# MoE block outputs stored plainly by slot from ScalarE's queue, pair rows gathered by slot at the end

## The edit

`ybuf` is indexed by slot and has 1920 rows. After each block ScalarE waits for `yo` and stores it with a plain DMA whose address comes from the block number; the index copy, the index table and the scatter on GpSimd are gone. At the end GpSimd waits for the stores and issues six indirect DMAs of 128 rows x 4 KB, one for each token tile and choice, that read `ybuf` by slot number. In layer 0 SyncE also writes zeros over the whole of `ybuf` once, after the loads of the output projection, and ScalarE waits for that before its first store. The routing arithmetic on VectorE loses the steps that served the scatter's row numbers. Declarations of semaphores and small buffers are cut from the diff.

```diff
@@ -39,6 +39,7 @@
 NBX = NB + 2
+YROWS = -(-NBX * BLK // P) * P
 RING = 6
@@ -174,11 +173,11 @@
         (btab,) = overlay([("btab", [P, HEADS * BM * GRID_W], F32)])
-        yo, xs, xg, sg, hp, hm, _, mst, mbias = overlay([
+        yo, xs, xg, sg, hp, hm, _, mst, mbias, zrow = overlay([
             ("yo", [P, WD], F32), ("xs", [P, KD, BLK], F32), ("xg", [P, WD], F32),
             ("sg", [P, FW], F32), ("hp", [P, FW], F32), ("hm", [P, G, BLK], F32),
             ("small_gap", [P, 3136 - (WD + KD * BLK + WD + 3 * FW)], F32), ("mst", [P, 2, 512], F32),
-            ("mbias", [G, 2, 512], F32)])
+            ("mbias", [G, 2, 512], F32), ("zrow", [P, 512], F32)])
         sb("small_region", [P, 6144])
@@ -206,7 +205,7 @@
 
-        ybuf = nc.dram_tensor("ybuf", (TOPK * NT * P + BLK, D), F32).ap()
+        ybuf = nc.dram_tensor("ybuf", (YROWS, D), F32).ap()
         bpad = nc.dram_tensor("bpad", (2, HEADS * BM, BREP, P), F32).ap()
@@ -352,6 +352,9 @@
                 if l == 0:
+                    sp.wait_ge(zero_rdy, 1)
+                    sp.dma_start(ybuf.rearrange("(p a) (h d) -> p (a h) d", p=P, d=512),
+                                 zrow[:, :].unsqueeze(1).to_broadcast([P, 2 * YROWS // P, 512])).then_inc(y_zero, 16)
                     for k in range(KD):
@@ -388,7 +391,6 @@
                 n_load = table(sp, T_NLD, BUFS + 1, NE)
-                n_blk = table(sp, T_NBLK, 24, NB)
                 n_all = table(sp, T_NALL, 24, NB + BUFS - 1)
@@ -403,11 +405,6 @@
 
-                wait_apart(sp, sp_steps, y_wr[l], n_blk * 16)
-                for t in range(NT):
-                    sp.dma_start(ypair[:, 2 * t:2 * t + 2, :],
-                                 ybuf[0:2 * NT * P, :].rearrange("(s t p) d -> p t s d", s=TOPK, p=P)[:, t])\
-                        .then_inc(yg_ld[l][t], 16)
             for t in range(NT):
@@ -418,6 +415,7 @@
 
+            pool.memset(zrow[:, :], 0.0).then_inc(zero_rdy, 1)
             for hf in range(2):
@@ -543,17 +541,6 @@
 
-                def store(b):
-
-                    wait_apart(pool, pool_steps, yo_rdy[l], b + 2)
-                    pool.tensor_copy(idy[:, :], rowi[:, bass.ds(b, 1)] if not isinstance(b, int) else rowi[:, b:b + 1])\
-                        .then_inc(idy_rdy[l], 1)
-                    wait_apart(pool, pool_steps, idy_rdy[l], b + 1)
-                    pool.indirect_dma_start(out=ybuf.rearrange("r (j w) -> (r j) w", j=G),
-                                            out_offset=bass.IndirectOffsetOnAxis(ap=idy[:, 0:1], axis=0),
-                                            in_=yo[:, :], in_offset=None,
-                                            bounds_check=G * (TOPK * NT * P + 1) - 1, oob_is_err=False).then_inc(y_wr[l], 16)
-
                 def next_gather(b):
@@ -564,15 +551,23 @@
                 next_gather(1)
-                store(0)
                 with pool.Fori(1, n_blk) as b:
                     next_gather(b + 1)
-                    store(b)
 
                 if l == 0:
                     load_affine(l, 1)
                 wait_apart(pool, pool_steps, gath[l], n_blk * 16 + 32)
                 wait_apart(pool, pool_steps, y_wr[l], n_blk * 16)
+                n_load = table(pool, T_NLD, BUFS + 1, NE)
+                for s in range(RING):
+                    wait_apart(pool, pool_steps, moe_land[l][s], n_load * 16)
+                for t in range(NT):
+                    for k in range(TOPK):
+                        at = TOPK * t + k
+                        pool.indirect_dma_start(out=ypair[:, at, :], out_offset=None, in_=ybuf,
+                                                in_offset=bass.IndirectOffsetOnAxis(ap=sloti[:, at:at + 1], axis=0),
+                                                bounds_check=YROWS - 1, oob_is_err=False)\
+                            .then_inc(yg_ld[l][t], 16)
                 if l == 0:
@@ -730,6 +725,8 @@
                 n_blk = table(act, T_NBLK, 24, NB)
+                if l == 0:
+                    act.wait_ge(y_zero, 16)
 
@@ -740,6 +737,10 @@
 
+                    act.wait_ge(yo_rdy[l], b + 2)
+                    dst = ybuf.rearrange("(b t) (j w) -> b j t w", t=BLK, j=G)[bass.ds(b, 1) if not isinstance(b, int) else slice(b, b + 1)]
+                    act.dma_start(dst.rearrange("o j t w -> (o j) t w"), yo[:, :]).then_inc(y_wr[l], 16)
+
                 body(0)
@@ -748,7 +749,7 @@
                 for t in range(NT):
-                    act.wait_ge(yg_ld[l][t], 16)
+                    act.wait_ge(yg_ld[l][t], 16 * TOPK)
                     act.activation(ysum[:, t, :], ypair[:, 2 * t, :], ACT.Copy, scale=gatew[:, 0, t:t + 1]).then_inc(y_half[l], 1)
@@ -1466,7 +1467,7 @@
                     v.tensor_scalar(rowf.rearrange("p (t k) -> p t k", k=TOPK)[:, :, k], cst[:, C_TOK:C_TOK + NT],
-                                    1.0 + k * NT * P, None, ALU.add)
+                                    1.0, None, ALU.add)
                 dve.drain()
@@ -1474,18 +1475,13 @@
                 dve.wait_ge(rt_pe[l], 5)
-                val, empty, half, tok = (rt[:, 3600 + i * NBX:3600 + (i + 1) * NBX] for i in range(4))
+                val, empty, tok = (rt[:, 3600 + i * NBX:3600 + (i + 1) * NBX] for i in range(3))
                 chain(v.tensor_scalar(val, ps[:, 1, 0:NBX], -1.0, None, ALU.add))
 
-                v.tensor_scalar(empty, val, 0.0, None, ALU.is_lt)
-                chain(v.tensor_scalar(half, val, float(NT * P), -float(NT * P), ALU.is_ge, ALU.mult))
-                chain(v.tensor_tensor(tok, val, half, ALU.add))
-                chain(v.scalar_tensor_tensor(tok, empty, cst[:, C_SKIP:C_SKIP + 1], tok, ALU.mult, ALU.add))
+                chain(v.tensor_scalar(empty, val, 0.0, None, ALU.is_lt))
+                chain(v.scalar_tensor_tensor(tok, empty, cst[:, C_SKIP:C_SKIP + 1], val, ALU.mult, ALU.add))
                 chain(v.tensor_scalar(tok, tok, 0.0, float(G), ALU.max, ALU.mult))
                 v.tensor_scalar(toki[:, :], tok, cst[:, C_PIECE:C_PIECE + 1], None, ALU.add).then_inc(tok_rdy[l], 1)
-                chain(v.scalar_tensor_tensor(half, empty, cst[:, C_SPARE:C_SPARE + 1], val, ALU.mult, ALU.add))
-                v.tensor_scalar(rowi[:, :], half, float(G), cst[:, C_PIECE:C_PIECE + 1], ALU.mult, ALU.add)
-
                 count, trips, spare, more = (one_row(a, 1) for a in (2045, 2046, 2047, 2048))
```

More of the change, by code:

```diff
@@ L159, in backbone_kernel @@
         sloti = sb("sloti", [P, 2 * NT], I32)
-        rowi = sb("rowi", [P, NBX], I32)
-        idy = sb("idy", [P, 1], I32)
         toki = sb("toki", [P, NBX], I32)
@@ L244, in backbone_kernel @@
         gu_used, dn_used = sem2("gu_used"), sem2("dn_used")
-        idx_rdy, idy_rdy, gath = sem2("idx_rdy"), sem2("idy_rdy"), sem2("gath")
+        idx_rdy, gath = sem2("idx_rdy"), sem2("gath")
+        zero_rdy, y_zero = sem("zero_rdy"), sem("y_zero")
         xs_rdy, hp_rdy, ht_done, sg_rdy, hm_rdy = sem2("xs_rdy"), sem2("hp_rdy"), sem2("ht_done"), sem2("sg_rdy"), sem2("hm_rdy")
```

## What the kernel has to compute

```python
def one_block(args):                       # one block of token rows of one expert
    tok, e, w = args
    xb = xt[tok]
    hb = jax.nn.silu(xb @ w_gate[e]) * (xb @ w_up[e])
    return (hb @ w_down[e]) * w[:, None].astype(h.dtype)
out = lax.map(one_block, (tok_buf.reshape(n_blocks, MOE_BLOCK), blk_e, w_buf.reshape(n_blocks, MOE_BLOCK)))
y = jnp.zeros_like(xt).at[tok_buf].add(out.reshape(-1, D))
```

## Baseline

| what | before |
|---|---|
| time, median of 3 | 1420.31 us |
| profiled execution: its time, its span | 1422.74 us, 1420.6 us |
| busy share PE / DVE / ACT / POOL | 76% / 28% / 13% / 18% |
| chain that ended last: DMA / PE / issue / DVE | 42% / 31% / 11% / 10% |
| of it `ring<-in_w_down_dram`, `ring<-in_w_up_dram` | 21%, 10% |
| of it `ybuf<-yo,idy`, `xg<-xmod,idx` | 5%, 3% |
| L552 scatters of `yo`: count, mean on GpSimd | 73, 1029 ns |
| L541 gathers to `xg`: count, mean on GpSimd | 77, 1050 ns |
| GB/s in the slices of 35.5 us, 320 to 711 us | 269 415 283 387 414 414 413 413 415 416 411 |
| GB/s in the slices from 213 to 320 us | 68 60 36 |

### Its profile

How to read it: one execution, slowest core, us unless ns; L and a number is a source line. 1 busy time by engine, 2 the same in 40 slices (tenths; PEclk the granted TensorE clock), 3 DMA queues, 4 the chain that set the end, 5 groups by cost and what they waited for, 6 DMA issues and landing times.

```text
span 1420.6 us, 26863 instructions
## 1 busy us (share of the span) xinstructions
PE 1083.1 (76%) x9857; PEld 565.1 (40%) x9858; DVE 401.5 (28%) x955; ACT 180.4 (13%) x485; POOL 254.3 (18%) x450
## 2 busy tenths in 40 slices
PE   5899998797677777657557999899838557778781
PEld 1333345444344444323223444565434323444440
DVE  0120217768311111101034002565861001111117
ACT  0110026300000000000012000552000000000000
POOL 2000002201133333212112010000023212333330
PEclk9999998898699999878787999899859977999996
DMA  9866891117979999999975993201089999989922
GB/s 370 302 241 257 338 363 68 60 36 269 415 283 387 414 414 413 413 415 416 411 266 119 119 149 116 74 1 60 36 328 413 412 415 416 413 347 372 414 109 109
DMA packets 85411, 389.73 MB, mean 274 GB/s; under 512 B 17612, under 2 KB 18124, under 8 KB 57720
## 3 DMA queue, kind: packets, MB, share of 16 engines
q1 hardware_dynamic: 63136, 349.77, 63.6%
q0 software_dynamic: 15200, 36.74, 9.1%
q10 hardware_dynamic: 7032, 2.68, 0.7%
HBM read 379.66 MB, written 17.44 MB: 280 GB/s over the span
## 4 chain that ended last, share of the span: by engine, by line
DMA 42%; PE 31%; issue 11%; DVE 10%; ACT 2%; DVEq 1%; POOLq 1%; POOL 1%; SPq 1%; ACTq 0%; PEldq 0%
DMA ring<-in_w_down_dram 21%; PE ps L806 15%; DMA ring<-in_w_up_dram 10%; DMA ybuf<-yo,idy 5%; PE ps L967 3%; PE ps L1065 3%; DMA xg<-xmod,idx 3%; PE ps L1083 2%; DMA ring<-in_w_ada_dram 1%; PE ps L782 1%; PE ps L912 1%; PE ps L894 1%; PE ps L901 1%; PE ps L934 1%; POOLq L451 1%
## 5 line engine op out<-in xcount | busy, mean ns | idle before, releaser
L1065 PE MATMUL ps<-ring,xs 128*32 128x256 f32 x4928 | 315.3, 410 | 120.2 <-DMA ring<-in_w_up_dram 80.7
L1065 PEld LDWEIGHTS ps<-ring,xs 128*32 128x32 f32 x4928 | 186.2, 117 | 244.0 <-issue 166.9
L806 PE MATMUL ps<-ring,hT 128*128 128x512 f32 x576 | 255.0, 602 | 8.1 <-ACT hT L630 4.3
L1083 PE MATMUL ps<-ring,hm 128*32 128x256 f32 x2464 | 157.8, 397 | 31.0 <-ACT hm L740 26.8
L806 PEld LDWEIGHTS ps<-ring,hT 128*128 128x128 f32 x576 | 109.6, 192 | 152.6 <-issue 142.3
L1083 PEld LDWEIGHTS ps<-ring,hm 128*32 128x32 f32 x2464 | 73.5, 113 | 91.0 <-ACT hm L740 41.1
L1540 DVE COPY yo<-ps 128x256 f32<-128x256 f32 x73 | 31.0, 425 | 229.2 <-DMA ybuf<-yo,idy 171.0
L541 POOL DMA_INDIRECT xg<-xmod,idx x77 | 80.8, 1050 | 66.0 <-POOL idx L538 62.2
L1532 DVE TENSOR_TENSOR hp<-sg,ps 128x128 f32<-128x128 f32 x73 | 21.0, 288 | 252.6 <-ACT sg L737 232.3
L737 ACT ACTIVATE sg<-ps 128x128 f32<-128x128 f32 x73 | 20.2, 277 | 561.2 <-PE ps L1065 554.9
L967 PE MATMUL ps<-ring,qT 128*128 128x512 f32 x192 | 85.7, 607 | 2.0 <-DVE qT L1348 1.6
(11 more groups left out here) (264 smaller groups left out, 833.9 us busy)
## 6 DMA issues: line engine op xcount, KB each, us to landing
ring<-in_w_gate_dram SPq DMA_DIRECT2D x82, 1024.0 KB
ring<-in_w_up_dram SPq DMA_DIRECT2D x82, 1024.0 KB
ring<-in_w_down_dram SPq DMA_DIRECT2D x82, 1024.0 KB
ring<-in_w_ada_dram SPq DMA_DIRECT2D x48, 1024.0 KB, 8.2
ring<-in_w_qkv_a_dram SPq DMA_DIRECT2D x12, 1024.0 KB, 5.3
ring<-in_w_qkv_b_dram SPq DMA_DIRECT2D x12, 1024.0 KB, 16.1
modb<-mdram POOLq DMA_DIRECT2D x12, 512.0 KB, 6.8
qkv<-ybuf SPq DMA_DIRECT2D x6, 1024.0 KB, 8.5
```

Of the source, the lines that this page charges most:

```text
L806: ins = mm(ps[:, 2 * t + hf, :], lhs[:, k, t * P:(t + 1) * P], raw[:, slot, kk * D + hf * 512:kk * D + (hf + 1) * 512], start=(k == 0), st ...
L1065: ins = mm(ps[j * BLK:(j + 1) * BLK, 1, 0:W].rearrange("p (a n) -> p a n", a=2), xs[:, k, :], w[:, :, at:at + FW], start=(k == 0), stop=(k ...
L1083: ins = mm(ps[j * BLK:(j + 1) * BLK, 5, 0:WD], hm[:, 2 * c + q, :], ring[:, slot + GU + c, q * D + j * WD:q * D + (j + 1) * WD], start=(c ...
```

## Measured

The edit cost 11.1% of the run time.

The changed kernel takes 1577.87 us (median of 4 runs, 1573.58 to 1581.95) against 1420.69 us for the kernel before beside it: a ratio of 1.1106, 95% interval 1.1076 to 1.1136, or 157 us more. The profiled execution has a span of 1571.8 us, 151 us above the 1420.6 us of before.

The account below looks back on a forecast made before the run. Both MoE stages were taken as a 414 GB/s weight stream, stalling in many-block stretches on side-by-side gather and store loops of about 7.6 us. Savings 2 + 6 + 1 = 9 us gave 1411.5 us, range 1401 to 1418.

Parts of the forecast that it names:

- the store loop: Many-block stretches of both MoE stages: scatter, landing and yo copy, about 7.6 us per block; claimed to go with the change.
- the end of a layer: Last yo copy to ScalarE's first pair: about 7.1 us after the change, saving 4 us in layer 0, 2 in layer 1.
- the gather loop stays: Many-block stretches: transpose, index copy, GpSimd issue and gather landing still take about 7.6 us per block after the change.
- the term: Expert stages: 0.1 us saved from each of some 28 blocks, about 2 us in all.
- The strongest counter-case: Expert stages: ScalarE's store beside the gather slows it 0.5 us in 28 blocks, giving 1427 us; slower overall had chance 0.09.
- The start: Routing ahead of each layer's first gather: three VectorE steps less, about 0.5 us saved per layer.
- The zeros: Writing 7.9 MB of zeros, queued near 200 us where little else moves until 348 us: claimed free.

## Looking back

### Why the forecast of 1411.5 us was wrong

**The main cause.** The plain store of a block names its destination as 4 column pieces of 32 rows, and a store of that shape runs on 4 of the 16 DMA engines, with 32 of its 128 pieces on each. Beside the weight stream it takes some 14 us to land, where the scatter that it replaced took 6. `yo` is a single buffer, so the loop of a block grew from 7.7 to as much as 15.4 us whenever weights were streaming. The two expert stages (first transpose to last copy to `yo`) took 70 and 75 us more, 145 of the 151 us between the profiled executions. With the same bytes sent to the same addresses from the same queue as four stores of 32 rows each, the kernel took 1433.4 us instead of 1577.9. With the one store kept and only the order of its pieces changed, so that the outermost loop of its destination has 2, 4, 8 and 16 steps, layer 0's stage took 468, 414, 361 and 340 us, and 32 steps gave 340 us again, which puts the limit at 16. No trace here names the engines that a transfer used, but beside its 128 packets of 1 KB a store left 2, 4, 8, 16 and 16 packets of 4 bytes in these five kernels (in the changed kernel 9636 packets more on its queue for 73 stores, 132 each), which fits one for each engine. The kernels with 2, 8, 16 and 32 steps put the pieces in other places than the later gather expects; they show the cost of the shape and are no remedy. The Trainium skill, page "DMA: Bandwidth & Descriptors", section "Why a DMA increments its semaphore by 16 and not by 1", says that a transfer takes the largest number of engines, up to 16, that divides the slowest dimension of both sides. By that rule the store had 4, and the traces agree in all five shapes and in the four stores with a slowest dimension of 32.

**The step that failed.** The forecast said that the change takes the store loop away, and gave as reason only that the plain store needs no index copy and no issue on GpSimd. Within the loop it put nothing for the landing of the store, on which the next copy to the single `yo` waits as before; that landing measured some 14 us. Its only figure for a plain store, about 2 us, stands in its sum for the end of a layer, where the scatter of the same size lands in 2.40 us with nothing beside it. There even the four-engine store takes only 3.31 us. Beside the stream each further piece on an engine costs far more: from 8 to 32 pieces per engine the median store went from 7.0 to 13.8 us, 6.8 / 24 = 0.28 us a piece, and without the stream from 2.27 to 3.31 us, 1.04 / 24 = 0.04 us a piece. The indirect scatter, with the same 128 pieces, had shown nothing of this: it landed in 5.5 to 6.6 us beside the stream. Even on all 16 engines the store loop does not go away. With 16 outer steps the chain in layer 1 runs through stores of 7.0 to 7.2 us, 7.7 us apart, where before it ran through scatters of 5.5 to 6.3 us, also 7.7 us apart: from copy to store 1.2 us was saved, and about as much was lost because this store lands later than the scatter. Why it does stays open.

**How the two stages lengthened.** The weights of about 20 experts need some 310 us of stream in layer 0 at 15.5 us each. At about 15 us a block 20 of the 37 blocks pass in that time, and the other 17 run at 6.8 us with the ring full: 310 + 116 = 426 us (an estimate), against 413.6 measured. Set up beforehand for 2 outer steps, with 24 us a block worked out from 4, 8 and 16, the same sum gave 473 us, and 467.9 was measured. The stores there were faster than that sum had them (median 18.0 us in the chain and not 23), so its closeness is in part luck.

**What the forecast had right: the gather loop stays.** It said that beside the store loop runs a gather loop just as long, so that the expert stages gain only 2 us. With 16 outer steps the chain of layer 0's block-bound stretch runs through gathers of 5.6 to 6.6 us, 7.9 us apart, and the stage is 340.1 us against 343.5 before, 3.4 us less; in layer 1, with 16 outer steps and the plain reload, it took 309.6 us against 312.2 before, 2.6 us less. So with a store on 16 engines the term is 6 us instead of 2 by one profile of each kernel, small as forecast. For the changed kernel itself it is +145 us. The kernel with 16 steps and the plain reload took 1410.8 us, near the 1411.5 of the forecast; that is no success of the forecast, as both the store and the reload differ from the change.

**The strongest counter-case named the wrong transfer.** It had the store run beside the gather and slow the gather by 0.5 us a block, for 1427 us. The gather was not slowed: its median landing in layer 0 is 5.8 us in the changed kernel and with 16 steps, and before, from the issue at 1236.01 us to the transpose that waited for it at 1242.18 us, it took 6.2 us. It was the store itself.

**The end of a layer.** The forecast had 7.1 us from the end of the last copy to the first pair in layer 1, 2 us less than before. Measured are 12.7 us: 3.3 for the store instead of 2, 2.5 of table load and waits on GpSimd up to the first gather instead of 0.5, 1.3 between the two issues instead of 1.05, and 5.4 from the second issue on instead of 3.55. Putting the plain reload back, beside a store with 16 steps, took 4.0 and 4.2 us off the two ends. The forecast had these ends at 6 us in the kernel's favour, and they cost it 7.6.

**The start.** The first transpose came 2.9 us earlier in the changed kernel, where 0.5 was forecast; in the six other kernels with the same routing steps it came 0.4 to 2.4 us earlier than before, so part of that is scatter from run to run. In layer 1, where another 0.5 us was forecast, the stretch ahead of the first transpose was 1.0 us longer. Of the four VectorE steps that the diff takes out, two stood ahead of the first gather, and not three; the two for the row numbers came behind it. The zeros were free as forecast: queued at 199.6 us, they took 35 us, and nothing on the path waited for them.

**What stays open.** 12.7 us remain between the kernel with four stores and the one before. Its profiled execution is 8.4 us longer than that of before: 5.1 us more in the two ends and 6.2 us more in layer 1's stage, whose loop is about 8 us a block with four issues, and 2.9 us less elsewhere. A single store on 16 engines that keeps the rows whole for the gather, and a cheaper end, were not tried together, nor was a second `yo` buffer, with which the next copy need not wait for the last store.

### What to carry to other kernels

Before a small transfer goes into a loop beside a saturated stream, look at the slowest (outermost) dimension of both its sides: here 16 and 32 gave the shortest stage, and 2, 4 and 8 each a longer one. A destination written as 4 column pieces has 4. Size a transfer by rows from the stretch in which it will run; an end with idle engines hides the fault (3.31 against 2.27 us here, but 13.8 against 7.0 us beside the stream). Replacing an indirect transfer by a plain one can change how long it takes to land, and not only who issues it (about 6 us became 14 here). And a buffer that waits for its store keeps the store in the loop, whoever issues it.

### What the runs showed of the hardware that was not expected

- One 128 KB store in 1 KB pieces, by outer steps of its destination: medians of 18.0, 13.8, 9.0 and 7.0 us in an expert stage with its weight stream (421 GB/s in the changed kernel) for 2, 4, 8 and 16 steps, and 4.83, 3.31, 2.66 and 2.27 us with nothing beside it.
- Each such store left 2, 4, 8 and 16 packets of 4 bytes beside its 128 packets of 1 KB, and 16 again with 32 steps: the packet count of the queue tells how wide a store ran.
- Two indirect gathers in a row are issued 1.3 us apart, and a table load with six waits on GpSimd puts 2.5 us between a landed store and the first gather.
- Four issues of 32 KB from ScalarE's queue step at 0.48 us each, while the one issue of the whole 128 KB takes 0.55 us, and the four land together in 6.0 us from the last issue.
